# Layer norm by blocks, a router with stationary weights, totals first and a prefix sum in steps, on the way to the experts of a transformer kernel

### Which function is being tuned?

```python
y = hybrid_mixer(x, ...)                       # ends with  concat(o_a, o_b, o_c) @ w_out
x = layer_norm(ALPHA * x + y, ln1_g, ln1_b)
y = hierarchical_moe(x, ...)
x = layer_norm(ALPHA * x + y, ln2_g, ln2_b)

def hierarchical_moe(x, ...):                  # 4 groups x 8 experts, top 2 of the best group
    g_logits = x @ w_rg + b_rg
    grp = argmax(g_logits);  p_grp = softmax(g_logits)[grp]
    e_logits = (x @ w_re + b_re)[grp]
    top_val, top_idx = top_k(e_logits, 2)
    gate = softmax(top_val) * p_grp
    # every (token, expert) pair gets a row in its expert's block of rows: its rank among the
    # expert's pairs; pairs beyond the block go to overflow blocks, placed by a cumulative sum
    out = sum over the 2 experts: gate * (silu(x @ w_gate[e]) * (x @ w_up[e])) @ w_down[e]
```

### Which lines change?

In the output linear, each block is normalized as soon as its second half has been drained: mean, square, root and the two passes by block, the last block's passes in two parts, and the turning waits for blocks and parts in place of a meeting of all engines. The router keeps its weights stationary and streams 512 tokens, and its 36 x 512 logits are turned back by four transposes. The totals are multiplied ahead of the ranks; the number of blocks past each expert's own comes from one comparison and one sum, and the cumulative sum of them from five shifted additions. Several small operations are merged, and the gates are worked out behind the row numbers. The second layer norm goes by blocks too.

```diff
@@
-def tensor_turn(pe, stage, kt, src, nb=NB):
+def tensor_turn(pe, stage, kt, src, nb=NB, ready=None):
     for k in range(kt):
+        if ready:
+            pe.wait_ge(*after(*ready(k)))
         bank = take(pe, (stage, "turned", k), (stage, "lo", k))
         for b in range(nb):
             ins = pe.transpose(bank[:, b * P:(b + 1) * P], src(b, k), ident)
@@
-def scalar_norm(a, stage, r, mean, var):
-    a.wait_ge(*after(stage, "mean"))
-    for b in range(NB):
-        a.activation(x[:, b, :], r[:, b, :], ACT.Square, bias=mean[:, b:b + 1],
-                     accum_out=var[:, b:b + 1]).then_inc(*SCALAR.up(stage, "var", b))
-    scalar_root(a, stage, var)
-
-def vector_norm(v, stage, r, sums, mean, var, gain, shift):
-    own(v, VECTOR).tensor_reduce(mean, sums, AX_X, ALU.add).then_inc(*VECTOR.up())
-    own(v, VECTOR).tensor_scalar(mean, mean, -1.0 / D, None, ALU.mult).then_inc(*VECTOR.up(stage, "mean"))
-    v.wait_ge(*after(stage, "var", NB - 1))
-    v.tensor_scalar(var, var, 1.0 / D, 1e-5, ALU.mult, ALU.add).then_inc(*VECTOR.up())
-    vector_root(v, stage, var, NB)
-    for b in range(NB):
-        own(v, VECTOR).scalar_tensor_tensor(x[:, b, :], r[:, b, :], mean[:, b:b + 1], gain, ALU.add,
+def scalar_norm(a, stage, r, mean, var, b):
+    a.wait_ge(*after(stage, "mean", b))
+    a.activation(x[:, b, :], r[:, b, :], ACT.Square, bias=mean[:, b:b + 1],
+                 accum_out=var[:, b:b + 1]).then_inc(*SCALAR.up(stage, "var", b))
+    scalar_root(a, f"{stage} {b}", var[:, b:b + 1])
+
+def vector_mean(v, stage, total, mean, b):
+    own(v, VECTOR).tensor_scalar(mean[:, b:b + 1], total, -1.0 / D, None, ALU.mult).then_inc(
+        *VECTOR.up(stage, "mean", b))
+
+def vector_norm_root(v, stage, var, b):
+    v.wait_ge(*after(stage, "var", b))
+    v.tensor_scalar(var[:, b:b + 1], var[:, b:b + 1], 1.0 / D, 1e-5, ALU.mult, ALU.add).then_inc(*VECTOR.up())
+    vector_root(v, f"{stage} {b}", var[:, b:b + 1], 1)
+
+def vector_norm(v, stage, r, mean, var, gain, shift, b, parts=1):
+    for part in range(parts):
+        c = slice(part * D // parts, (part + 1) * D // parts)
+        own(v, VECTOR).scalar_tensor_tensor(x[:, b, c], r[:, b, c], mean[:, b:b + 1], gain[:, c], ALU.add,
                                             ALU.mult).then_inc(*VECTOR.up())
-        own(v, VECTOR).scalar_tensor_tensor(x[:, b, :], x[:, b, :], var[:, b:b + 1], shift, ALU.mult,
-                                            ALU.add).then_inc(*VECTOR.up(stage, "x", b))
+        own(v, VECTOR).scalar_tensor_tensor(x[:, b, c], x[:, b, c], var[:, b:b + 1], shift[:, c], ALU.mult,
+                                            ALU.add).then_inc(*VECTOR.up(stage, "x", b, part))
@@
 sums1 = mem.tile("sums1", [P, NB, 2])
 gb1 = mem.tile("gb1", [P, 2, D])
 stage1 = mem.tile("stage1", [P, 2 * NB])
+mean1, var1 = stage1[:, 0:NB], stage1[:, NB:2 * NB]
 LN = I["ln_rows"]
 def gpsimd_o(g):
@@
 def scalar_o(a):
     scalar_turn(a, "yO", KD, hT)
-    scalar_linear(a, "O", lambda a, t, o: None)
-    scalar_norm(a, "n1", r1, stage1[:, 0:NB], stage1[:, NB:2 * NB])
+
+    def empty(a, t, o):
+        if t == 1:
+            scalar_norm(a, "n1", r1, stage1[:, 0:NB], stage1[:, NB:2 * NB], o)
+    scalar_linear(a, "O", empty)
     end("O", "act")
 def vector_o(v):
@@
     def empty(v, t, o):
         half = slice(t * 512, (t + 1) * 512)
+        if t and o:
+            vector_norm_root(v, "n1", var1, o - 1)
         v.wait_ge(*after("O", "sum", t, o))
         v.scalar_tensor_tensor(r1[:, o, half], x[:, o, half], ALPHA, banks.of("O", t, o)[:, :], ALU.mult, ALU.add,
                                accum_out=sums1[:, o, t:t + 1]).then_inc(*VECTOR.up("O", "out", t, o))
+        if t:
+            total = sums1[:, o, 0:1]
+            own(v, VECTOR).tensor_tensor(total, total, sums1[:, o, 1:2], ALU.add).then_inc(*VECTOR.up())
+            vector_mean(v, "n1", total, mean1, o)
+            if o == 0:
+                v.wait_ge(*after("gb1"))
+            else:
+                vector_norm(v, "n1", r1, mean1, var1, gb1[:, 0, :], gb1[:, 1, :], o - 1)
     vector_linear(v, "O", empty)
-    v.wait_ge(*after("gb1"))
-    vector_norm(v, "n1", r1, sums1[:, :, :], stage1[:, 0:NB], stage1[:, NB:2 * NB], gb1[:, 0, :], gb1[:, 1, :])
+    vector_norm_root(v, "n1", var1, NB - 1)
+    vector_norm(v, "n1", r1, mean1, var1, gb1[:, 0, :], gb1[:, 1, :], NB - 1, parts=2)
     end("O", "dve")
@@
 least = mem.tile("least", [P, NB])
 pgrp = mem.tile("pgrp", [P, NB])
 both = mem.tile("both", [P, NB, NE])
-per_e = mem.tile("per_e", [P, 6, NE])
-pair = mem.tile("pair", [P, NE, NE])
+per_e = mem.tile("per_e", [P, 5, NE])
+lgT = mem.tile("lgT", [NG + NE, T])
+prefix = mem.tile("prefix", [P, 2, 2 * NE])
+past = mem.tile("past", [P, NE, T // ROWS - 1])
 over = mem.tile("over", [P, N_OVER, NE])
 over_f = mem.tile("over_f", [P, N_OVER])
 dest_f = mem.tile("dest_f", [P, 2, NB])
@@
     end("route", "pool")
 def tensor_route(pe):
-    meet(pe, "O")
-    tensor_turn(pe, "route", KD, x_block)
+    for b in range(NB - 1):
+        pe.wait_ge(*after("n1", "x", b, 0))
+    tensor_turn(pe, "route", KD, x_block, ready=lambda k: ("n1", "x", NB - 1, k * 2 // KD))
+    bank = take(pe, ("route",), ("lgT",))
     pe.wait_ge(*after("wr lo"))
-    pe.wait_ge(*after("route", "lo", KD - 1))
+    for k in range(KD):
+        pe.wait_ge(*after("route", "lo", k))
+        ins = product3(pe, bank[0:NG + NE, :], (wr.hi[:, k, :], wr.lo[:, k, :]), (hT.hi[:, k, :], hT.lo[:, k, :]),
+                       k == 0, k == KD - 1)
+    ins.then_inc(*TENSOR.up("route", "sum"))
+    bank = take(pe, ("logits",), ("lg",))
+    pe.wait_ge(*after("lgT"))
     for b in range(NB):
-        bank = take(pe, ("route", b), ("lg", b))
-        blk = slice(b * P, (b + 1) * P)
-        for k in range(KD):
-            ins = product3(pe, bank[:, 0:NG + NE], (hT.hi[:, k, blk], hT.lo[:, k, blk]),
-                           (wr.hi[:, k, :], wr.lo[:, k, :]), k == 0, k == KD - 1)
-        ins.then_inc(*TENSOR.up("route", "sum", b))
+        ins = pe.transpose(bank[:, b * (NG + NE):(b + 1) * (NG + NE)], lgT[0:NG + NE, b * P:(b + 1) * P],
+                           ident[0:NG + NE, 0:NG + NE])
+    ins.then_inc(*TENSOR.up("logits"))
+    total = take(pe, ("total",), ("counted",))
     rank = take(pe, ("rank",), ("ranked",))
-    total = take(pe, ("total",), ("counted",))
     pe.wait_ge(*after("both"))
+    product(pe, total[:, 0:NE], [(ones[:, :], both[:, m, :]) for m in range(NB)], "total")
     for b in range(NB):
         product(pe, rank[:, b * NE:(b + 1) * NE],
                 [(con("before"), both[:, b, :])] + [(ones[:, :], both[:, m, :]) for m in range(b)], "rank", b)
-    product(pe, total[:, 0:NE], [(ones[:, :], both[:, m, :]) for m in range(NB)], "total")
     end("route", "pe")
 def scalar_route(a):
-    meet(a, "O")
-    scalar_turn(a, "route", KD, hT)
     a.wait_ge(*after("wr in"))
     a.copy(wr.hi[:, :, :], wr_raw[:, :, :]).then_inc(*SCALAR.up("wr hi"))
+    scalar_turn(a, "route", KD, hT)
+    a.wait_ge(*after("route", "sum"))
+    a.copy(lgT[:, :], banks.of("route")[0:NG + NE, :]).then_inc(*SCALAR.up("lgT"))
+    a.wait_ge(*after("gate gap"))
+    a.activation(gate[:, 1, :], gate[:, 1, :], ACT.Exp).then_inc(*SCALAR.up("gate exp"))
     a.wait_ge(*after("eg"))
     a.activation(eg[:, :, :], eg[:, :, :], ACT.Exp).then_inc(*SCALAR.up("eg exp"))
-    a.wait_ge(*after("gate gap"))
-    a.activation(gate[:, 1, :], gate[:, 1, :], ACT.Exp).then_inc(*SCALAR.up("gate exp"))
     end("route", "act")
 def last(v, n):
@@
     own(v, VECTOR).tensor_tensor(dst, c, last(least[:, :], n), ALU.is_equal).then_inc(*VECTOR.up())
 def vector_route(v):
-    meet(v, "O")
-    vector_turn(v, "route", KD, hT)
     v.wait_ge(*after("wr hi"))
     v.tensor_tensor(wr.lo[:, :, :], wr_raw[:, :, :], wr.hi[:, :, :].bitcast(F32),
                     ALU.subtract).then_inc(*VECTOR.up("wr lo"))
+    vector_turn(v, "route", KD, hT)
+    cnt, n_over, first_row, home, away = (per_e[:, i, :] for i in range(5))
+    v.memset(prefix[:, :, :], 0.0).then_inc(*VECTOR.up())
+    v.tensor_scalar(home, iota, float(ROWS), None, ALU.mult).then_inc(*VECTOR.up())
     bias = rows[:, ROW_LAYOUT["b_group"][0]:ROW_LAYOUT["b_group"][0] + NG + NE]
-    for b in range(NB):
-        v.wait_ge(*after("route", "sum", b))
-        v.tensor_tensor(lg[:, b, :], banks.of("route", b)[:, 0:NG + NE], bias, ALU.add).then_inc(*VECTOR.up("lg", b))
+    v.wait_ge(*after("logits"))
+    v.tensor_tensor(lg[:, :, :], banks.of("logits")[:, 0:NB * (NG + NE)].rearrange("p (b n) -> p b n", b=NB),
+                    bias.unsqueeze(1).to_broadcast([P, NB, NG + NE]), ALU.add).then_inc(*VECTOR.up("lg"))
     vector_pick(v, grp[:, :, :], lg[:, :, 0:NG], NG, top[:, 0, :])
-    own(v, VECTOR).tensor_tensor(eg[:, :, :], lg[:, :, 0:NG], last(top[:, 0, :], NG), ALU.subtract).then_inc(*VECTOR.up("eg"))
-    v.wait_ge(*after("eg exp"))
-    v.tensor_reduce(pgrp[:, :], eg[:, :, :], AX_X, ALU.add).then_inc(*VECTOR.up())
```

(81 more changed lines are left out.)

### Where does the old version spend its time?

How to read it: one execution, slowest core, us unless ns; L and a number is a source line. 1 busy time by engine, 2 the same in 40 slices (tenths; PEclk the granted TensorE clock), 3 DMA queues, 4 the chain that set the end, 5 groups by cost and what they waited for, 6 DMA issues and landing times.

```text
span 2701.4 us, 29146 instructions
## 1 busy us (share of the span) xinstructions
PE 2312.9 (86%) x11308; PEld 1854.8 (69%) x11308; DVE 1382.4 (51%) x2367; ACT 1032.3 (38%) x1615; POOL 136.9 (5%) x102
## 2 busy tenths in 40 slices
PE   7999787479888298988979999989896698899999
PEld 5787566445444187866768887878775687788877
DVE  1326353557665565385655554345456655455533
ACT  2324242156554325233543332233344444333331
POOL 2000100000000210110000000012000000000000
PEclk8799889589999599988989999989889899999999
DMA  7329211489996320101212332231210122132222
GB/s 232 115 72 214 48 63 74 170 289 363 359 357 212 126 94 23 41 32 47 94 47 94 102 101 91 97 117 47 75 47 1 47 79 78 60 96 94 94 94 78
DMA packets 137918, 308.23 MB, mean 114 GB/s; under 512 B 16643, under 2 KB 84227, under 8 KB 124815
## 3 DMA queue, kind: packets, MB, share of 16 engines
q1 hardware_dynamic: 123504, 259.10, 28.1%
q0 software_dynamic: 14272, 47.20, 5.9%
HBM read 275.25 MB, written 38.33 MB: 116 GB/s over the span
## 4 chain that ended last, share of the span: by engine, by line
PE 57%; DVE 10%; DMA 8%; ACT 4%; issue 3%; POOL 0%; SPq 0%; DVEq 0%; POOLq 0%; ACTq 0%
PE bank L348 15%; PE bank L349 15%; PE bank L350 15%; PE bank L344 7%; DMA xg<-rows_in 7%; PE bank L548 2%; PE bank L746 1%; PE bank L1663 1%; PE bank L1664 1%; DVE prob_df L809 1%; ACT w_hi L504 1%; DVE prob_na L809 1%; DVE w_lo L414 0%; DVE prob_ml L2196 0%; ACT w_hi L409 0%
## 5 line engine op out<-in xcount | busy, mean ns | idle before, releaser
L414 DVE TENSOR_TENSOR w_lo<-raw,w_hi 128x2048 fp32r<-128x2048 f32 (+1 forms) x107 | 246.9, 2308 | 396.3 <-ACT w_hi L409 396.3
L409 ACT CAST w_hi<-raw 128x2048 fp32r<-128x2048 f32 (+1 forms) x107 | 202.6, 1894 | 414.3 <-PE bank L350 414.3
L348 PE MATMUL bank<-hT_hi,w_hi 128*128 128x512 f32 x888 | 348.7, 393 | 0.0
L349 PE MATMUL bank<-hT_lo,w_hi 128*128 128x512 f32 x888 | 347.7, 392 | 0.0
L350 PE MATMUL bank<-hT_hi,w_lo 128*128 128x512 f32 x888 | 347.3, 391 | 0.0
L348 PE MATMUL bank<-w_hi,hT_hi 128*128 128x512 f32 (+4 forms) x832 | 301.3, 362 | 6.9 <-DVE gates_of L2049 3.0
L349 PE MATMUL bank<-w_lo,hT_hi 128*128 128x512 f32 (+4 forms) x832 | 300.0, 361 | 0.0
L350 PE MATMUL bank<-w_hi,hT_lo 128*128 128x512 f32 (+4 forms) x832 | 299.9, 360 | 0.0
L348 PEld LDWEIGHTS bank<-hT_hi,w_hi 128*128 128x128 f32 x888 | 168.2, 189 | 36.8 <-issue 1.7
L350 PEld LDWEIGHTS bank<-hT_hi,w_lo 128*128 128x128 f32 x888 | 168.0, 189 | 35.1
L349 PEld LDWEIGHTS bank<-hT_lo,w_hi 128*128 128x128 f32 x888 | 168.0, 189 | 34.7
(11 more groups left out here) (599 smaller groups left out, 3871.3 us busy)
## 6 DMA issues: line engine op xcount, KB each, us to landing
gate_up<-in_w_experts SPq DMA_DIRECT2D x64, 1024.0 KB, 26.8
raw<-in_ffn_w_up SPq DMA_DIRECT2D x88, 512.0 KB, 4.4
down<-in_w_experts SPq DMA_DIRECT2D x32, 1024.0 KB, 26.4
raw<-in_ffn_w_down SPq DMA_DIRECT2D x22, 1024.0 KB, 4.8
rows_in<-qB POOLq DMA_DIRECT2D x1, 12032.0 KB, 64.3
raw<-in_ev_w_in SPq DMA_DIRECT2D x10, 1024.0 KB, 5.6
xg<-rows_in SPq DMA_DIRECT2D x32, 256.0 KB, 25.9
rows_out<-yo SPq DMA_DIRECT2D x32, 256.0 KB, 25.7
```

What stands on the lines that cost most here:

```text
L348: pe.matmul(dst, w[0], m[0], start=start, stop=False)
L349: pe.matmul(dst, w[0], m[1], start=False, stop=False)
L409: a.copy(h.hi[:, 0:n], raws[i % N_RAW][:, 0:n]).then_inc(*SCALAR.up("w hi", i))
L414: v.tensor_tensor(h.lo[:, 0:n], raws[i % N_RAW][:, 0:n], h.hi[:, 0:n].bitcast(F32), ALU.subtract).then_inc(*VECTOR.up("w lo", i))
```

### How long did it take before?

| what | before |
| --- | --- |
| median of 3 runs | 2715.09 us |
| the profiled execution's own time | 2703.21 us |
| its span in the profile | 2701.4 us |
| busy TensorE (PE) | 2312.9 us, 86% |
| busy VectorE (DVE) | 1382.4 us, 51% |
| busy ScalarE (ACT) | 1032.3 us, 38% |
| mean granted TensorE clock | 0.918 of full |
| DMA traffic | 308.23 MB, mean 114 GB/s |

### What was expected?

One chain from output linear to first expert was taken to set the end, shifting the DMA-bound expert stage whole. Router with earlier start 12, pick 1, row numbers 8, second norm 1.5: about 23 us, giving 2692 us, 2680 to 2705 in 8 of 10.

### What happened to the run time?

Faster: a run takes 1.4% less time than it did.

| what | before | after |
| --- | --- | --- |
| median of the runs | 2714.4 us (4 runs) | 2676.39 us (4 runs, 2675.42 to 2683.6) |
| ratio to before, 95% interval | | 0.9863 (0.9836 to 0.9889) |
| the profiled execution's own time | 2703.21 us | 2683.6 us |
| its span in the profile | 2701.4 us | 2681.8 us |
| busy PE / DVE / ACT | 2312.9 / 1382.4 / 1032.3 us | 2304.3 / 1382.6 / 1033.1 us |

The kernel is faster by 38 us, 1.4% (30 to 45 us by the interval). The busy times hardly move; what moved is how long the engines wait for each other on one chain. The profile after is of the slowest of its four runs, and the profile before is of an execution faster than all four runs of that kernel, so the two spans differ by less than the medians.

The account below looks back on a forecast made before the run.

Parts of the forecast that it names:

- the router's matmuls: Router: 24 matmuls of 512 columns at the low clock take 10.3 us; logits near 498, 12 us earlier with the earlier start.
- First norm: First layer norm, by blocks: VectorE stays the limit, last pass at 479 instead of 481.2; gain about 3 us.
- The turning and what follows the matmuls: Around the router: turning starts half a block earlier, router matmuls follow its last turn, turning the logits back costs about 2 us.
- Pick: Logits to the products, 7.8 us before: some 1.2 us of gate work moves behind; counted as 1 us in the sum.
- Row numbers: Products to row numbers, 16.7 us before: totals first puts the prefix under the rank products, saving 8 us.
- Second norm: Second layer norm, after the experts, done by blocks: gains 1.5 us.
- Whether the expert stage passes the gain on: Expert stage, at 359 GB/s with DMA engines full: weights stream only as blocks are used, so the chain's gain shifts it whole.
- The rival: Expert stage, in the old router's forecast: it swallows the 16 us shift, time within 5 us of 2676; no chance given.
- The feared collision of weights and scatter: Scatter and expert stage: weight transfers collide with scatter, low clock lasts longer, all gain lost, 2720 us; slower given 0.03.

### Why was the prediction right in direction and too small?

The forecast was faster, 23 us, 2692 us with 2680 to 2705 as the range; measured were 38 us and 2676.4, outside the range. Its chain was the right one: output linear, norm, router, pick, row numbers, scatter, experts. The main cause of the measured gain is that this chain, from the first drain of the output linear's second half to the row numbers, fell from 80.4 to 48.7 us, 31.6 us, of which the router with its turning is 17.0. With the three parts of that chain put back one at a time, the chain grew by 13.7 us (old router), 8.8 (old way to the row numbers) and 6.1 (old first norm), 28.6 together.

**The step that failed: the router's matmuls were costed at 1.2 GHz.** The forecast said that 24 matmuls of 512 columns take 24 x 0.43, 10.3 us, at the low clock, and that the logits come 12 us earlier. They took 5.5 us at 2.4 GHz, and the logits came 22.3 us earlier. Of the 10.3 us between the two, 4.8 are the clock of these matmuls, 4.6 their earlier start and 0.8 the turning back, both below. The trace before had been read in long stretches, with mean clocks of 0.52 (473 to 487 us) and 0.56 (487 to 510); finer windows of it show what they hid (stretch, busy PE, PEld, DVE, ACT, POOL, granted clock, DMA share, GB/s):

```profile
484.00:486.00 2.00, 2.00 (x11) 2.00 (x10) 1.68 (x3) 1.33 (x3) 0.00 (x0) 0.50 1.02 422
486.00:487.00 1.00, 1.00 (x10) 1.00 (x9) 0.84 (x2) 0.80 (x2) 0.00 (x0) 0.80 1.02 426
487.00:489.50 2.50, 0.47 (x5) 0.23 (x3) 2.40 (x5) 2.48 (x5) 0.00 (x0) 1.00 1.00 419
489.00:490.00 1.00, 0.44 (x3) 0.45 (x4) 0.50 (x2) 0.82 (x1) 0.00 (x0) 0.91 0.98 418
490.00:510.00 20.00, 20.00 (x94) 19.90 (x94) 0.59 (x3) 0.00 (x0) 0.00 (x0) 0.50 0.89 374
```

The turning had raised the clock to 2.4 GHz before the router began; the clock fell as the first 36-column matmuls ran, behind 2.1 us of idle time, and stayed at 1.2 GHz for 20 us, though PE was busy all the time. In the kernel after, the turning raises it too and the wide matmuls keep it. The windows of after:

```profile
478.00:480.00 2.00, 2.00 (x12) 2.00 (x11) 1.91 (x4) 1.01 (x2) 0.00 (x0) 0.50 0.16 16
480.00:481.00 1.00, 1.00 (x9) 1.00 (x8) 0.73 (x2) 0.73 (x3) 0.00 (x0) 0.80 0.65 156
481.00:489.00 8.00, 7.24 (x42) 4.14 (x39) 3.85 (x8) 3.25 (x8) 0.00 (x0) 1.00 1.00 420
490.00:491.00 1.00, 0.00 (x0) 0.00 (x0) 0.83 (x6) 0.10 (x1) 0.00 (x0) 0.82 1.01 426
491.00:495.00 4.00, 0.00 (x0) 0.00 (x0) 3.55 (x14) 0.00 (x0) 0.00 (x0) 0.50 1.01 426
```

Two experiments tell what decided it. With the narrow matmuls placed directly behind the turning, without the 2.1 us of idle time that they had before, the clock fell nevertheless and they took 16.6 us. With the wide matmuls held back until the same 2.1 us had passed, the clock stayed and they took 5.5 us. So the form of the matmuls decides whether the clock is kept, with the gap or without; what in the form does it was not tried apart. When the narrow ones lose it does differ: at the first of them in the kernel before, 2.8 us into them with the old router put back behind the same gap, 4.5 us into them without the gap. Why is open. The gain of the router's matmuls has two parts: at 1.2 GHz, 96 narrow ones take 20.5 us by their spacing of 0.213 and 24 wide ones 10.3 by theirs of 0.43 (worked out; no run had the wide ones at that clock), and the clock takes the 10.3 down to 5.5. The forecast had the first part alone.

The Trainium skill, in TensorE: Matmul & The Clock Gate (Part 1), says that a monitor sets the clock "based on how busy the PE has been recently". The turning agrees, with a granted clock of 0.50 in its first half and 1.00 in its second. The narrow matmuls without the gap do not bear it out as it stands: the profile's busy share of PE was 1.00 while the clock fell.

This term does not by itself put the measured time outside the range. With every term set to what the traces show, 33 us in place of 23, the forecast would have been near 2682 us, inside the range; the rest, some 5 us, is in no trace (see what stays open).

**The other terms.**
- First norm: forecast 3 us, with VectorE as the limit; measured 5.3 to the first turn. VectorE is the limit, as said: it drains the blocks 5.08 us apart, where TensorE delivered them 2.72 apart before. The forecast had the last pass end 24.9 us after the first drain, and it ended 23.2 after it: that is most of the difference. With the first norm put back in one piece the chain grew by 6.1 us and the kernel took 2682.8 us, a rise that the time alone can't tell from nothing.
- The turning and what follows the matmuls: the forecast had the matmuls beginning some 31.6 us after the first drain, by its own sum, and about 2 us for turning the logits back; they began after 27.0, and turning back took 1.2. Apart from the norm's share, the earlier start is the turning, which took 5.0 us, its second half at the raised clock, where that sum left some 7 (an estimate: 31.6 less the 24 or so at which the first turn would start).
- Pick: 1.2 us forecast, 1.0 measured.
- Row numbers: 8 us forecast, 8.4 measured; with that part put back the chain grew by 8.8 us.
- Second norm: 1.5 us forecast, 1.3 measured in the trace with that part alone.
- Whether the expert stage passes the gain on: the forecast said that it shifts as a whole. The whole gain, 38 us with an interval of 30 to 45, is no less than the 31.6 of the chain, and with the router put back the chain grew by 13.7 us and the time, by the ratios, by 13.0, with 9 to either side. The rival, that weight loads fill the DMA engines anyway and swallow the gain, falls. The feared collision of weights and scatter did not show: the scatter's eight issues span 11.9 us before and after, and from the row numbers to the first turn of gathered rows there are 21.2 us before and 20.8 after. The expert stage did run longer in the profile after, at a mean granted clock of 0.94 and 319 GB/s against 0.96 and 332; but with only the second norm changed and the chain as before it was as long, 328.9 us, at 0.94 and 318 GB/s.

**What stays open.** The traces account for 31.6 and 1.3 of the 38 us. The other 5 us are inside the interval of 30 to 45, and what makes them was not found. The expert stage lasted between 316.2 and 328.9 us in eight profiles, and that is what moves single executions apart; why it does was not tried. Without chain and stage, the eight profiled times leave 2303 to 2308 us. By that the medians would put the stage at 326 to 331 us before and 320 to 325 after, an estimate that no profile shows directly: the missing 5 us may lie in a shorter expert stage, and the eight profiles show no tie between a shorter chain and a longer stage.

### What carries over to other kernels?

Before costing a matmul at a granted clock, read the clock in windows of a microsecond or two around it: what the operations ahead leave, and whether the new form keeps it, can be worth as much as the count of instructions. For a product with one small side, try the narrow operand stationary and the long side moving, even if its result has to be turned back: here 5.5 us and 1.2 replaced 20.5. Where a stage at the limit of the DMA engines begins only when a chain of small operations ends, with its first weights already loaded, what the chain gains can reach the end: here 31.6 us of it stand beside 38 measured, 30 to 45.

### What did the runs show of the hardware?

- TensorE was busy 1.00 of each microsecond with 128x36 matmuls, each with a weight load of its own, and the granted clock went from 1.00 to 0.50 during them: 2.8 us after the first with the old router put back, 4.5 us after it with no idle time ahead. In the kernel before it fell within the first three and stayed at 0.50 for the other 20 us. With 24 matmuls of 512 columns on 36 stationary columns it stayed at 1.00 to the last of them.
- The turning, 32 matmuls of 128 columns back to back, began at a granted clock of 0.50 and reached 1.00 after 2.8 us in the kernel after and 5.1 in the kernel before.
- A 36-column matmul with its weight load follows the one before after 0.11 us at 2.4 GHz and 0.21 us at 1.2 GHz; a 512-column one after 0.23 and 0.43 us.
- The expert stage, 96 MB of weights at the limit of the DMA engines (a share of 1.02), took 316.5 and 328.9 us in two executions with the same instructions up to its end.
